# Attention units of the last token tile moved behind the first expert gathers of the next mixer

**Trace summary.** How to read it: one execution, slowest core, us unless ns; L and a number is a source line. 1 busy time by engine, 2 the same in 40 slices (tenths; PEclk the granted TensorE clock), 3 DMA queues, 4 the chain that set the end, 5 groups by cost and what they waited for, 6 DMA issues and landing times.

```text
span 2520.2 us, 35252 instructions
## 1 busy us (share of the span) xinstructions
PE 1779.5 (71%) x13118; PEld 848.4 (34%) x13118; DVE 1640.0 (65%) x3836; ACT 970.2 (38%) x2654; POOL 978.6 (39%) x896
## 2 busy tenths in 40 slices
PE   7998889897875868556665566766987655656554
PEld 5877566544542224112221122221544211111111
DVE  1544457878997675677766776764377666666665
ACT  3411147553433333335433353542334333333333
POOL 3014123344443443355444444442034445444442
PEclk9999989998988879678887788987998878687877
DMA  8268669999999999999999999998279999999997
GB/s 345 77 274 342 264 244 373 403 421 395 369 363 422 420 422 377 417 421 421 421 421 418 415 419 421 412 398 352 101 299 420 421 421 421 414 414 421 416 417 287
DMA packets 127821, 938.58 MB, mean 372 GB/s; under 512 B 17153, under 2 KB 18177, under 8 KB 20641
## 3 DMA queue, kind: packets, MB, share of 16 engines
q0 software_dynamic: 114800, 807.34, 78.2%
q1 hardware_dynamic: 12848, 128.97, 12.7%
HBM read 935.10 MB, written 1.15 MB: 371 GB/s over the span
## 4 chain that ended last, share of the span: by engine, by line
DMA 40%; PE 33%; DVE 10%; issue 6%; ACT 6%; POOL 4%; SPq 0%; POOLq 0%; DVEq 0%; ACTq 0%
DMA arena<-in_experts,expert_cur 39%; PE ps L2024 12%; PE ps L1217 11%; POOL arena L1930 4%; DVE arena L2106 4%; ACT diag L1950 2%; PE ps L1229 2%; PE ps L1766 2%; PE ps L1242 2%; ACT coef L1946 1%; PE ps L1442 1%; DMA arena<-in_w_mod 1%; PE ps L1423 1%; ACT acts L1945 1%; DVE straight L1984 1%
## 5 line engine op out<-in xcount | busy, mean ns | idle before, releaser
L2024 PE MATMUL ps<-arena,diag 64*64 64x512 f32 x6144 | 989.2, 772 | 639.1 <-ACT diag L1950 636.3
L1930 POOL DMA_INDIRECT arena<-in_experts,expert_cur x768 | 909.7, 1185 | 1281.8 <-PE ps L2024 985.2
L2106 DVE CUSTOM_DVE_ANT_0 arena<-arena 128x1024 f32<-128x1024 f32 x768 | 942.9, 1228 | 572.9 <-DMA arena<-in_experts,expert_cur 564.3
L2024 PEld LDWEIGHTS ps<-arena,diag 64*64 64x64 f32 x6144 | 241.0, 160 | 1288.1 <-ACT diag L1950 935.9
L1945 ACT ACTIVATE acts<-dots 128x2 f32<-128x2 f32 x384 | 78.2, 204 | 1029.7 <-DVE dots L2106 1029.1
L1950 ACT ACTIVATE diag<-consts,coef 128x128 f32<-128x128 f32 x768 | 266.1, 393 | 12.5
L1946 ACT ACTIVATE coef<-acts,gate_cur 128x1 f32<-128x1 f32 x768 | 184.9, 288 | 12.6
L1217 PE MATMUL ps<-wring 128*128 128x256 f32 (+2 forms) x568 | 144.7, 406 | 0.7 <-DVE wring L2706 0.7
L1217 PE MATMUL ps<-arena,wring 128*128 128x256 f32 (+1 forms) x576 | 118.8, 366 | 6.4 <-issue 5.6
L1217 PEld LDWEIGHTS ps<-wring 128*128 128x128 f32 x568 | 99.2, 193 | 62.7 <-issue 53.9
L1217 PEld LDWEIGHTS ps<-arena,wring 128*128 128x128 f32 x576 | 102.6, 202 | 24.6 <-issue 12.4
(11 more groups left out here) (378 smaller groups left out, 1822.1 us busy)
## 6 DMA issues: line engine op xcount, KB each, us to landing
wring<-in_w_mod SPq DMA_DIRECT2D x18, 2048.0 KB, 10.0
wring<-in_ev_w_in SPq DMA_DIRECT2D x14, 1024.0 KB, 9.6
arena<-in_w_mod SPq DMA_DIRECT2D x6, 2048.0 KB, 10.4
wring<-in_ev_w_in SPq DMA_DIRECT2D x6, 2048.0 KB, 14.1
arena<-in_experts,expert_cur POOLq DMA_INDIRECT x768, 12.2
wring<-in_w_q SPq DMA_DIRECT2D x5, 2048.0 KB, 11.7
wring<-in_ev_w_out SPq DMA_DIRECT2D x3, 2048.0 KB, 12.5
wring<-in_od_w_out SPq DMA_DIRECT2D x2, 2048.0 KB, 8.2
```

The source lines that it names most:

```text
L1930: nc.gpsimd.indirect_dma_start(ring[:, k % RING, :], None, table, bass.IndirectOffsetOnAxis(ap=expert_cur[:, par, k:k + 1], axis=0),).then ...
L2024: last = nc.tensor.matmul(ps[rows_of(o), sum_bank(G // PH, i, c), :], diag[rows_of(i), slot, rows_of(i)], ring[rows_of(i), slot, D + 512 * ...
L2106: ins = nc.vector.tensor_tensor_reduce(out=ring[:, slot, 0:D], in0=ring[:, slot, 0:D], in1=place, scale=1.0, scalar=0.0, op0=ALU.mult, op1 ...
```

**Old kernel.**

| what | before |
|---|---|
| median of three runs | 2523.17 us (2519.55 to 2525.32) |
| profiled execution, its span | 2522.06 us, 2520.2 us |
| TensorE, VectorE, ScalarE busy | 71%, 65%, 38% |
| DMA engines busy 1300 to 1740, 1800 to 1840, 1860 to 2480 | 1.01, 0 to 0.01, about 1.01 |
| bytes moved 1300 to 1740, 2000 to 2100 | 415 and 421 GB/s |
| last dot product's end, last residual's end | 2504.36, 2514.17 us |
| attention units' TensorE work, 1740 to 1915: scores, transposes | 8.3 + 4.5, 5.2 us |

**Reference program.**

```python
qx, kx, vx = mla_project(hx, od_w_in[j], od_q_norm[j], od_kv_norm[j], od_w_uq[j], od_w_ukv[j], rows, cols)
yx = attn_out(block_attention(qx, jnp.concatenate([kx, kc], axis=1), jnp.concatenate([vx, vc], axis=1)), od_w_out[j])
x = x + mod_x[2][:, None, :] * yx
hx2 = modulate(rms_norm(x, norm2[i]), mod_x[3], mod_x[4])
x = x + mod_x[5][:, None, :] * peer(hx2, p_w_q[i], p_keys[i], p_u[i], p_v[i])

def peer(h, w_q, sub_keys, u_tab, v_tab):      # for 128 tokens at a time
    q = (hb @ w_q).reshape(P_BLOCK, P_HEADS, 2, P_DKEY // 2)
    s = jnp.einsum('thpk,hpnk->thpn', q, sub_keys)
    # top 16 of each half, top 16 of their 256 sums -> idx, sc
    gate = softmax(sc)
    act = gelu(einsum('td,thkd->thk', hb, u_tab[idx]))
    return einsum('thk,thkd->td', gate * act, v_tab[idx])
```

**Change tried.** In the pause tile 3's query latents are multiplied in three pieces between other TensorE work, tile 2's norm, query projection and scores of the first head pair come ahead of tile 3's units, and the first ranking runs in one piece. Only the scores of four units and the first two units' softmax stay in the pause; the rest is staged into the first gathers of layer 1. The units' buffers lie in the ring's eighth slot, which joins after two heads. In the last head of a layer the last two experts are summed singly. The sums of odd and even slots stand in banks of their own, so that the odd ones, which end earlier, can be gated and added to x ahead of the even ones.

```diff
+        PAIRS = [(k, k + 1) for k in range(0, TOPK, GRP)]
+        LAST_TILES = (3, 5)
+        SINGLES_FROM = 14
+        TAIL_GROUPS = PAIRS[:SINGLES_FROM // GRP] + [(k,) for k in range(SINGLES_FROM, TOPK)]
...
+        UNITS_SLOT = 14336 // (2 * D)
+        SHORT_HEADS = 2
...
+                    late = n - 4 * PH * TOPK
+                    if late < 0:
+                        slot = k % RING
+                    elif late < SHORT_HEADS * TOPK:
+                        slot = late % (RING - 1)
+                    else:
+                        slot = (UNITS_SLOT, 4, 5, 6, 0, 1, 2, 3)[late % RING]
...
-            if G == 4 * PH and k == LATE_SLOT:
-                pool.wait_ge(product.sem, product.count(("oT", UNITS - 1)))
+            if G == 4 * PH + SHORT_HEADS and k == 0:
+                pool.wait_ge(product.sem, product.count(("oT", HC // 2 - 1)))
             nc.gpsimd.indirect_dma_start(
...
+        def crossed_residual_dve(dve, T_, t):
+
+
+            dve.wait_ge(bc_landed[f"pg{T_ // 5}",], 16 if T_ == 5 else 32)
+            dve.wait_ge(slot_free, (T_ + 1) * SLOTS - TOPK + SINGLES_FROM + RING)
+            if T_ == 3:
+                dve.wait_ge(product.sem, product.count(("o", HC // 2 - 1)))
+            else:
+                dve.wait_ge(product.sem, product.count(("q1", 3, 3)))
             for i in range(2):
-                nc.vector.tensor_copy(straight.rearrange("p (a b) -> p a b", a=2)[rows_of(i)], sum_of(T_, i, i)).then_inc(
-                    peer_straight, 1)
-            dve.wait_ge(peer_straight, 2 * T_ + 2)
+                nc.vector.tensor_tensor(by_banks(straight[:, :])[rows_of(i)], crossed_sum(T_, i),
+                                        by_banks(last_gate(T_))[rows_of(1 - i)], ALU.mult).then_inc(peer_crossed, 1)
             dve.wait_ge(peer_crossed, 2 * T_ + 2)
-            dve_step(nc.vector.tensor_tensor(place, place, straight[:, :], ALU.add))
+            dve_step(nc.vector.tensor_tensor(x[:, t, :], x[:, t, :], straight[:, :], ALU.add))
+
+        def straight_residual_dve(dve, T_, t):
+
+
+            tile_summed(dve, T_)
+            nc.vector.tensor_tensor(by_banks(straight[:, :]), straight_sum(T_), by_banks(last_gate(T_)), ALU.mult).then_inc(
+                peer_straight, 1)
+            dve.wait_ge(peer_straight, T_ + 1)
+            x_ready.mark(nc.vector.tensor_tensor(x[:, t, :], x[:, t, :], straight[:, :], ALU.add), (f"p{T_ // 5}", t))
...
+                        for k in ks:
+                            odd = k % 2 if len(ks) == 2 else 0
+                            o = (i + odd) % 2
+                            last = nc.tensor.matmul(ps[rows_of(o), sum_bank(G // PH, odd, c), :],
+                                                    diag[rows_of(i), k % RING, rows_of(i)],
+                                                    ring[rows_of(i), RING_SLOT[G, k], D + 512 * c:D + 512 * c + 512],
                                                     start=opens, stop=True, skip_group_check=True)
-                last.then_inc(slot_free, GRP)
+                last.then_inc(slot_free, len(ks))
...
+        def unit_scores_pe(pe, p):
+
+            banks = [out_bank(pe, ("sc", u)) for u in pair_of(p)]
+            for i in range(2):
+                nc.tensor.matmul(banks[i], qnT[3][:, 2 * p + i, :], knT[:, 2 * p + i, :], start=True, stop=False)
+            for i, u in enumerate(pair_of(p)):
+                product.mark(nc.tensor.matmul(banks[i], qrT[3][rows_of(i), p, :], krT[rows_of(i), :], start=False,
+                                              stop=True), ("sc", u))
+
+        def unit_max_dve(dve, u):
+            c = slice(u, u + 1)
+            dve_step(nc.vector.tensor_reduce(smax[:, c], in_bank(dve, ("sc", u)), AX, ALU.max))
+            nmax_ready.mark(nc.vector.tensor_scalar(nsmax[:, c], smax[:, c], -SC, None, ALU.mult), u)
+
+        def unit_exp_act(act, u):
+            bank = in_bank(act, ("sc", u))
+            act.wait_ge(nmax_ready.sem, nmax_ready.count(u))
+            if u >= HC + 3:
+                act.wait_ge(product.sem, product.count(("pT", u - 3)))
+            free_bank(nc.scalar.activation(prob[u % 3], bank, ACT.Exp, bias=nsmax[:, u:u + 1], scale=SC,
+                                           accum_out=ssum[:, u:u + 1]), ("sc", u))
+
+        def unit_scale_dve(dve, u):
+            c = slice(u, u + 1)
+            taken(dve, ("sc", u))
+            dve_step(nc.vector.reciprocal(srec[:, c], ssum[:, c]))
+            prob_ready.mark(nc.vector.tensor_scalar(prob[u % 3], prob[u % 3], srec[:, c], None, ALU.mult), u)
+
+        def unit_turn_pe(pe, u):
+            pe.wait_ge(prob_ready.sem, prob_ready.count(u))
+            bank = out_bank(pe, ("pT", u))
+            for k in range(4):
+                last = nc.tensor.transpose(bank[:, k * P:(k + 1) * P], prob[u % 3][:, k * P:(k + 1) * P], const(IDENT))
+            product.mark(last, ("pT", u))
+
+        def unit_turned(eng, copy, u):
+            free_bank(copy(probT[:, u % 2, :], in_bank(eng, ("pT", u))), ("pT", u))
+
+        def unit_outputs_pe(pe, p):
+            bank = out_bank(pe, ("oT", p))
+            for i, u in enumerate(pair_of(p)):
+                taken(pe, ("pT", u))
+                h = u % HC
+                last = accumulate(bank[:, i * P:(i + 1) * P], [(vatt[k][:, h * P:(h + 1) * P],
+                                                                probT[:, u % 2, k * P:(k + 1) * P]) for k in range(NTOK)])
+            product.mark(last, ("oT", p))
...
-                latent_act(act, "lq", 3)
...
+                latent_act(act, "lq", 3)
+                turn_latent_act(act, "cqT", 3)
                 norm_act(act, "p1", 2, hx2_1[2], (x_ready.sem, x_ready.count(("m1", 2))))
                 table(ACT.Exp)
-                for g in range(2):
-                    nope_take(act, copy, 3, g)
+                nope_take(act, copy, 3, 0)
+                norm_take(act, copy, "p1", 2, 0, 0, hT1)
+                q1_take(act, copy, 2, 0)
+                nope_take(act, copy, 3, 1)
                 rope_take(act, copy, 3)
-                for u in range(HC, UNITS + 2):
-                    if u == TURN_STEP:
-                        norm_take(act, copy, "p1", 2, 0, 0, hT1)
-                    if u == TURN_STEP + 1:
-                        q1_take(act, copy, 2, 0)
-                    if u == TURN_STEP + 4:
-                        gate_exp_act(act, 4 * PH)
-                    if u < UNITS:
-                        bank = in_bank(act, ("sc", u))
-
-                        act.wait_ge(nmax_ready.sem, nmax_ready.count(u))
-                        if u >= HC + 3:
-                            act.wait_ge(product.sem, product.count(("pT", u - 3)))
-                        free_bank(A_(prob[:, u % 3, :], bank, ACT.Exp, bias=nsmax[:, u:u + 1], scale=SC,
-                                     accum_out=ssum[:, u:u + 1]), ("sc", u))
-                    if u >= HC + 2:
-                        turn_probs(u - 2)
+                gate_exp_act(act, 4 * PH)
+                for u in range(HC, HC + 3):
...
-                rope_queries(dve, 3)
+                latent_dve(dve, "lq", 3)
                 dve.wait_ge(bc_landed["g1",], 16)
                 for c in range(2):
                     residual_half(dve, "out1", "m1", 2, c, gate1, rows1[2])
                 dve.wait_ge(bc_landed["p1",], 32)
                 norm_dve(dve, step, "p1", 2, hx2_1[2], scale_p1, shift_p1)
-                first_rank = RANKS[4 * PH]
-                for u in range(HC, UNITS + 3):
-                    if u == TURN_STEP:
-                        norm_take(dve, V.tensor_copy, "p1", 2, 1, 0, hT1)
-                    if u < UNITS:
-                        c = slice(u, u + 1)
-                        step(V.tensor_reduce(smax[:, c], in_bank(dve, ("sc", u)), AX, ALU.max))
-                        nmax_ready.mark(V.tensor_scalar(nsmax[:, c], smax[:, c], -SC, None, ALU.mult), u)
-                    if HC + 1 <= u <= UNITS:
-
-                        v = u - 1
-                        c = slice(v, v + 1)
-                        taken(dve, ("sc", v))
-                        step(V.reciprocal(srec[:, c], ssum[:, c]))
-                        prob_ready.mark(V.tensor_scalar(prob[:, v % 3, :], prob[:, v % 3, :], srec[:, c], None,
-                                                        ALU.mult), v)
-                    if u >= HC + 3:
-                        take_o(u - 3)
-                    if u == TURN_STEP + 2:
-                        s1_take(dve, V.tensor_copy, 2, 0)
-                        s1_taken(dve, 2, 0)
-                    if u >= TURN_STEP + 2:
-                        i = u - TURN_STEP - 2
-                        rank_steps(first_rank, FIRST_RANK[i], FIRST_RANK[i + 1])
+                norm_take(dve, V.tensor_copy, "p1", 2, 1, 0, hT1)
+                rope_queries(dve, 3)
+                s1_take(dve, V.tensor_copy, 2, 0)
+                s1_taken(dve, 2, 0)
```

(220 more changed lines are left out.)

112 lines of the change are left out of this document (42 added, 70 removed).

**Estimate beforehand.** Expert gathers bound both layers; with DMA engines full through layer 1, the end follows its first gather. Layer ends, pause and query latents sum to 22 us earlier, less 6 for seven slots: net 16, likeliest 2507 us, range 2498 to 2519.

**Outcome.** Change in run time: -1.0%.

| what | before | after |
|---|---|---|
| median, timed side by side (4 runs each) | 2521.36 us (2513.20 to 2525.32) | 2493.56 us (2490.98 to 2495.01) |
| ratio, 95% interval | | 0.9895 [0.9878, 0.9913] |
| profiled execution, its span | 2522.06 us, 2520.2 us | 2490.98 us, 2489.2 us |
| layer 0: last gather issued | 1731.0 us | 1719.0 us |
| layer 0: end of the last dot product, of the last residual | 1744.2, 1755.3 us | 1733.8, 1740.1 us |

A forecast was written before the change was run, and what follows sets the result against it.

The forecast's parts named there:

- a shorter pause before the first gather of layer 1: Between layer 0's end and layer 1's first gather: 12 us off, plus 1.5 us for the query latents.
- The wait that the prediction put at 8 us: Between the second tile's normalized rows and the copy of its first scores: waiting behind attention units, about 8 of 16.5 us.
- the ranking: In the pause, 1831 to 1842.9 us: two attention units inside it, about 3.2 us, would go.
- The ends of the layers: From last dot product to residual, five DVE passes of 1.24 us: 4.8 us saved in layer 0, 3.6 at the kernel's end.
- the loss of 6 us for the ring of seven slots: Layer 1, two heads: slots turn over in about 20 us, seven allow 17.5; queueing partly shrinks, so only 6 us lost.
- layer 0, which the sum put at nothing: Layer 0's gathers: no term in the prediction, which counted only the layer's end there, 4.8 us.
- the prediction's way to a slower kernel: Layer 1: landings stay at 12.3 us, losing 12 us, and units' TensorE work adds 18: 2531 us; slower had chance 0.08.

**Why the kernel got faster, and by more than predicted.**

Predicted were 2507 us, within 2498 to 2519; measured were 2493.6 us.

**The main cause: a shorter pause before the first gather of layer 1.** The prediction said that the DMA engines are full through layer 1 (their busy share is about 1.01, at some 420 GB/s), so that the end follows the start of the first gather, and that 13.5 us come off the pause. That was right in its mechanism and nearly in size. From the last residual of layer 0 to the first gather the pause fell by 15.0 us, from 88.4 to 73.4. The wait that the prediction put at 8 us, between the second tile's normalized rows and the copy of its first scores, shrank by 9.2, and the ranking by 3.2 as forecast (8 and 3.2 are 11.2, which the prediction counted as 12). Counted from the residual, the new keys' scores for the second tile start 1.9 us earlier and its output projection 2.7, since the query latents are multiplied in pieces in TensorE's gaps; the second tile's query projection 6.6, since it no longer waits behind the scores of two attention units; the copy of the first scores 11.9, since neither TensorE's nor VectorE's unit work stands before it; and the end of the ranking 15.0, without two units inside. With the attention moved and the old sums kept, the kernel took 2504.5 us, beside 2518.4 for the kernel before: 13.9 us less, where its trace has 15.0 less in the pause and 1.2 more in layer 1. With the first gather of the changed kernel held back by 12.1 us and nothing else changed, the time rose by 11.8 us, from 2493.6 to 2505.3. So the end moves with the first gather of layer 1, within 2 us.

The Trainium skill, "DMA: Bandwidth & Descriptors", section Bandwidth, gives 425 GB/s for a load of 16 MB from HBM issued by GpSimd, with the other core of the pair idle. The trace agrees, with 421 GB/s from 2000 to 2100 us.

**The ends of the layers: right, the first with some luck.** Predicted were 4.8 us (11.1 - 6.2 is 4.9) and 3.6; the first traces show 4.8 and 3.5. Behind the last dot product come five VectorE passes of 1.2 us, and the last TensorE group is hidden beside the first three. From the last dot product's end to the residual's, the three traces with the old sums have 9.8 to 11.5 us and the five with the new ones 6.3 to 6.5, so 11.1 was one execution's value; on the mean an end gains 4.1 us.

**The step that failed: the loss of 6 us for the ring of seven slots; and layer 0, which the sum put at nothing.** The prediction said that for two heads a gather has only seven slots, each of which turns over in about 20 us where 17.5 would be needed, and took off 6 us for it. This term was mis-sized. From its first to its last issue layer 1 took the changed kernel 3.2 us longer (650.1 us against 646.9), 1.7 in its second trace, 2.5 on the mean. With seven slots kept for four heads in place of two the kernel took 2495.2 us against 2493.6, and its layer 1 no longer (649.4 us). How much of the 2.5 us is the ring's and how much the units' isn't shown. The prediction let only a part of a landing's 12.3 us shrink and left 8 us of sum and issue beside it. But with seven slots a landing took 9.5 us at the median, where eight had 12.3, and the DMA share stayed at 0.99 to 1.01: the shorter landing made up for the missing slot (9.5 and 8 are 17.5). The same holds for the prediction's way to a slower kernel, 2531 us by starved gathers: it needed landings that stay at 12.3 us.

**What the sum left out: layer 0.** The prediction took the new sums to matter only at the layers' ends. Of eight traces, the three with the old sums need 1395.3 to 1397.2 us from the first to the last gather of layer 0, the five with the new ones 1387.3 to 1392.9, 6.4 us less on the mean. There was room for it: over the gathers of layer 0 the engines of the kernel before moved 405 GB/s, over those of layer 1 416. Two of the 6.4 us lie at the opening of the second tile, where TensorE had to wait for two half copies of the first tile's sum, 2.5 us, and now waits 1.1 us for one add. The rest is not located, and the size isn't settled. The new sums alone, with the attention left in the pause, took 2511.3 us, 7.0 us less than before; put on top of the moved attention they took off 10.9 (2504.5 to 2493.6). With some 8 us for the two ends that leaves 0 to 3 us for layer 0, though the interval of the first of these gains, 3 to 15 us, also holds the ends with the whole of the 6.4.

**The sum as it should have been.** 15.0 (pause) + 8.3 (ends) + 6.4 (layer 0) - 2.5 (layer 1) is 27.2 us; measured were 27.8 us by the medians of four runs, 24.8 against the 13 later runs of the kernel before. The predicted 16 us fall short by 6.4 for layer 0, 3.5 for the ring and 1.5 for the pause. The forecast was also counted down from 2523.17 us, the median of three runs, and three of the 13 later runs, which went from 2513 to 2527 us, were slower than that.

**What to carry to other kernels.**

When a stretch keeps the DMA engines full, look at when its first transfer starts: list what that transfer needs (here scores, ranking, indices), run that first on each engine, in order, and put everything else behind it, even if it then runs beside the transfers. Don't take a queued landing time as a fixed cost: before pricing a smaller ring, ask how much of the landing is the queue that the ring itself makes. And where a helper at a tile's end is rewritten, price it at each tile's opening too, not at the last one only.

**What the runs showed of the hardware that was not expected.**

A gather's landing shrank from 12.3 us (eight slots) to 9.5 us (seven), and the engines still moved 398 and then 418 GB/s, where the kernel before moved 421; layer 1 as a whole took no longer than with seven slots for half as many heads (649.4 us against 650.1 and 648.4), so over these 64 gathers the eighth slot would have bought little. A VectorE pass over 64 partitions takes as long as one over 128: two multiplications of 64x1024 took 2.48 us together, one of 128x1024 took 1.23, each with one operand in PSUM. And one kernel's executions differ by more than three runs show: the kernel before ran from 2513 to 2527 us, and in one of its traces the granted clock was 0.79 in a part of the pause where another had 1.00, and that pause took 93.0 us in place of 88.4.
